# A hybrid diffusion trunk: the hyena branch's short convolutions and one branch's merged add on GpSimd instead of VectorE

## What was changed

GpSimd takes the `short` steps, each now one scaled copy with bias, two scaled copies into a scratch tile and four shifted additions instead of four fused multiply-adds, since the scaled copy and the addition are separate instructions there. The scratch tile `short_t` is the storage of `folds`, which the folds overwrite afterwards. GpSimd also adds the second gated branch (`i == 1`) to `merged`; VectorE still multiplies by the gate and writes the product into one of two buffers, and no longer adds it. A new semaphore lets the first `conv` step wait for the convolutions. Both new pieces of work follow the order of steps on GpSimd, so the folds come after the adds of the second branch.

```diff
@@ -366,6 +366,7 @@
         areaO = sb("areaO", [P, 8 * T])
         tiny = sb("tiny", [P, 32])
         folds = sb("folds", [P, 2, 2, P])
+        short_t = folds[:, :, :, :].rearrange("p b s c -> p (b s c)")[:, 0:T]
 
         with nc.sbuf_tensor("g_hi", [P, C, T], F32R) as g_hi, nc.sbuf_tensor("g_lo", [P, C, T], F32R) as g_lo:
             pass
@@ -472,6 +473,7 @@
         osq_ready, onorm_ready = sem("osq_ready"), sem("onorm_ready")
         merged_done, th_ready = sem("merged_done"), sem("th_ready")
         y_ready, spec_mm, spec_ready, conv_mm = sem("y_ready"), sem("spec_mm"), sem("spec_ready"), sem("conv_mm")
+        short_ready, pool_order = sem("short_ready"), sem("pool_order")
         fold_ready, parts_ready = sem("fold_ready"), sem("parts_ready")
         out_done, kv_out, y_fin = sem("out_done"), sem("kv_out"), sem("y_fin")
 
@@ -1189,10 +1191,9 @@
                                 dve.wait_ge(merged_done, a - 1)
 
                         dve.scalar_tensor_tensor(dst, ths[i][:, n % 2, :], 1.0, ps_br[:, 0:T], ALU.add, ALU.mult).then_inc(drained, 1)
-                        if i:
+                        if i > 1:
                             dve.wait_ge(drained, at + 1)
-                            if a:
-                                dve.wait_ge(merged_done, a)
+                            dve.wait_ge(merged_done, a)
                             dve.tensor_tensor(merged[:, n, :], merged[:, n, :], dst, ALU.add).then_inc(merged_done, 1)
                     elif kind == "merged":
                         if step[1] == 0:
@@ -1315,18 +1316,6 @@
                         blk = step[1]
                         dve.wait_ge(o_hi_ready, 8 * l + out_pair(3, blk) + 1)
                         dve.tensor_tensor(o_lo[:, buf(3), blk, :], sub_n, o_hi[:, buf(3), blk, :].bitcast(F32), ALU.subtract).then_inc(o_lo_ready, 1)
-                    elif kind == "short":
-                        j = step[1]
-                        z, u = hy[:, j, :], hy[:, j + 1, :]
-                        w0, w1, w2, b = (vcol(V_SHORT + 24 * l + 4 * j + i) for i in range(4))
-                        dve.wait_ge(drained, p.n0 + 16 + j + 1)
-                        link(dve.tensor_scalar(z, u, w1, b, ALU.mult, ALU.add))
-                        for w, shift in ((w0, -1), (w2, 1)):
-                            for t0, t1 in GROUPS:
-                                a0, a1 = (t0 + 1, t1) if shift < 0 else (t0, t1 - 1)
-                                link(dve.scalar_tensor_tensor(z[:, a0:a1], u[:, a0 + shift:a1 + shift], w, z[:, a0:a1], ALU.mult, ALU.add))
-                        if j in (0, 1):
-                            dve.memset(tiny[:, 28:29], 0.0).then_inc(y_ready, 1)
                     elif kind == "spectrum":
                         _, o, fc = step
                         q = 6 * l + 3 * o + fc
@@ -1344,6 +1333,8 @@
                         _, o, blk = step
                         y, gate = hy[:, blk, :], hy[:, 2 + 2 * o + blk, :]
                         dve.wait_ge(conv_mm, 4 * l + 2 * o + blk + 1)
+                        if o + blk == 0:
+                            dve.wait_ge(short_ready, l + 1)
                         skip, ps = vcol(V_SKIP + 4 * l + 2 * o + blk), (ps_s, ps_o)[blk]
                         order[0] += 1
                         dve.scalar_tensor_tensor(y[:, 0:2 * P], y[:, 0:2 * P], skip, ps[:, 0:2 * P], ALU.mult, ALU.add).then_inc(dve_order, 1)
@@ -1377,6 +1368,13 @@
 
         @block.gpsimd
         def _(pool):
+            order = [0]
+
+            def link(ins):
+                order[0] += 1
+                ins.then_inc(pool_order, 1)
+                pool.wait_ge(pool_order, order[0])
+
             def up(p):
                 with pool.Fori(0, p.iters) as i:
                     for s in range(2):
@@ -1445,6 +1443,26 @@
 
                         pool.wait_ge(kv_out, 16 * 6 * (l + 1))
                         pool.dma_start(late, consts[:, K_LATE:K_ALL]).then_inc(late_in, 16)
+                    elif step[:2] == ("gate", 1):
+                        n = step[2]
+                        pool.wait_ge(drained, p.n0 + FUSED0 + C + n + 1)
+                        pool.tensor_tensor(merged[:, n, :], merged[:, n, :], v_all[:, 3 + n % 2, :], ALU.add).then_inc(merged_done, 1)
+                    elif step[0] == "short":
+                        j = step[1]
+                        z, u = hy[:, j, :], hy[:, j + 1, :]
+                        w0, w1, w2, b = (vcol(V_SHORT + 24 * l + 4 * j + i) for i in range(4))
+                        pool.wait_ge(drained, p.n0 + 16 + j + 1)
+                        link(pool.tensor_scalar(z, u, w1, b, ALU.mult, ALU.add))
+                        for w, shift in ((w0, -1), (w2, 1)):
+                            link(pool.tensor_scalar(short_t, u, w, None, ALU.mult))
+                            for g, (t0, t1) in enumerate(GROUPS):
+                                a0, a1 = (t0 + 1, t1) if shift < 0 else (t0, t1 - 1)
+                                ins = pool.tensor_tensor(z[:, a0:a1], z[:, a0:a1], short_t[:, a0 + shift:a1 + shift], ALU.add)
+                                link(ins)
+                        if j in (0, 1):
+                            pool.memset(tiny[:, 31:32], 0.0).then_inc(y_ready, 1)
+                        if j == 5:
+                            pool.memset(tiny[:, 31:32], 0.0).then_inc(short_ready, 1)
                     elif step[0] == "rope":
                         j = step[1]
                         tgt, turned = rope_of(j), swapped[:, j, :]
```

## What the kernel has to compute

```python
def hyena(u, lp):
    B, L, _ = u.shape
    w = lp['hy_short_w']
    up = jnp.pad(u, ((0, 0), (1, 1), (0, 0)))
    z = up[:, :L] * w[0] + up[:, 1:L + 1] * w[1] + up[:, 2:] * w[2] + lp['hy_short_b']
    v, x1, x2 = jnp.split(z, 3, axis=-1)
    filt_f = jnp.fft.rfft(hyena_filters(L, lp), axis=0)
    y = v.astype(F32)
    for o, gate in enumerate((x1, x2)):
        yf = jnp.fft.rfft(y, n=2 * L, axis=1)
        conv = jnp.fft.irfft(yf * filt_f[None, :, o], n=2 * L, axis=1)[:, :L]
        y = gate.astype(F32) * (conv + lp['hy_skip'][o].astype(F32) * y)
    return y.astype(u.dtype)

def token_mixing(h, lp, l, ctx_cache):
    ...
    branches = (from_heads(a_o), from_heads(b_o), c_o, from_heads(d_o))
    gates = jax.nn.sigmoid(gate_in.reshape(B, L, N_BRANCH, D_MODEL))
    merged = gates[:, :, 0] * (branches[0] @ lp['w_branch'][0])
    for i in range(1, N_BRANCH):
        merged = merged + gates[:, :, i] * (branches[i] @ lp['w_branch'][i])
    return merged @ lp['w_out'], ctx_out
```

## Baseline

| what | measured |
|---|---|
| time, median of 3 runs | 1952.43 us (1952.23 to 1955.13) |
| the profiled execution: its time, its span | 1955.13 us, 1953.3 us |
| TensorE busy, share of the span | 1894.8 us, 97% |
| VectorE busy | 1455.7 us, 75% |
| ScalarE busy | 793.1 us, 41% |
| GpSimd busy | 319.6 us, 16% |
| chain that ended last, by engine | PE 89%, DVE 7%, ACT 2% |
| VectorE's short convolutions, 440 to 700 us (one layer) | 2.8 us (6 of L1323) and 5.8 and 4.2 us (24 of L1327) |
| VectorE's merged add out of the two buffers of the second and third branch, same stretch | 16 of L1196, 569 ns each |
| TensorE, VectorE, GpSimd busy, 480 to 520 us | 39.07, 33.70, 0.00 us |
| the same, 560 to 600 us | 36.05, 26.49, 5.76 us; granted clock 0.91 |

### One profiled run, no edit

One profiled execution on the slowest core, in us unless ns is written; L12 is line 12 of the kernel. 1 busy time (PEld: TensorE's weight loads), 2 busy tenths in 40 slices (PEclk: granted clock), 3 DMA queues, 4 the chain that ended last, 5 costly groups with the idle time before them and its releaser, 6 DMA issues.

```text
span 1953.3 us, 28879 instructions
## 1 busy us (share of the span) xinstructions
PE 1894.8 (97%) x10900; PEld 1817.2 (93%) x10900; DVE 1455.7 (75%) x2459; ACT 793.1 (41%) x1317; POOL 319.6 (16%) x297
## 2 busy tenths in 40 slices
PE   6999999899989999999999999989999999999998
PEld 4999999788879999999999999978888899999998
DVE  4899888778767568888888788877787766774444
ACT  4323236334552453332453333543455434433333
POOL 3201004241002021010231010322400112110002
PEclk8999999999989999999999999989999999999998
DMA  8777763332222356666475656432323234543332
GB/s 328 266 243 239 225 215 132 132 95 98 90 74 94 118 188 198 211 199 215 162 246 190 208 179 220 162 126 87 119 68 106 78 109 151 194 140 126 122 129 76
DMA packets 82959, 310.50 MB, mean 159 GB/s; under 512 B 9460, under 2 KB 10890, under 8 KB 82080
## 3 DMA queue, kind: packets, MB, share of 16 engines
q1 hardware_dynamic: 80064, 298.64, 46.1%
q0 software_dynamic: 2784, 10.41, 1.6%
HBM read 306.13 MB, written 2.88 MB: 158 GB/s over the span
## 4 chain that ended last, share of the span: by engine, by line
PE 89%; DVE 7%; ACT 2%; issue 1%; DMA 0%; POOL 0%; SPq 0%; DVEq 0%; ACTq 0%; POOLq 0%
PE bank L1507 50%; PE ps_att L1507 28%; PE ps_br L1507 3%; DVE lo L896 1%; PE ps_att L1753 1%; PE ps_o L1780 1%; PE ps_att L1523 1%; PE ps_att L1762 1%; DVE tiny L1280 1%; ACT pr L827 0%; DMA areaG<-w_ada 0%; ACT hi L630 0%; PE ps_att L1721 0%; PE ps_o L1721 0%; DVE areaG L1327 0%
## 5 line engine op out<-in xcount | busy, mean ns | idle before, releaser
L630 ACT ACTIVATE hi<-raw 128x1024 fp32r<-128x1024 f32 (+1 forms) x396 | 431.2, 1092 | 588.5 <-PE bank L1507 324.7
L896 DVE TENSOR_TENSOR lo<-raw,hi 128x1024 fp32r<-128x1024 f32 (+1 forms) x396 | 522.7, 1323 | 64.0 <-ACT hi L630 63.6
L1507 PE MATMUL bank<-h_hi,hi 128*128 128x384 f32 (+1 forms) x1536 | 534.4, 348 | 15.6 <-issue 7.3
L1507 PE MATMUL bank<-h_hi,lo 128*128 128x384 f32 (+1 forms) x1536 | 521.4, 339 | 0.0
L1507 PE MATMUL bank<-h_lo,hi 128*128 128x384 f32 (+1 forms) x1536 | 521.1, 339 | 0.0
L1507 PEld LDWEIGHTS bank<-h_hi,hi 128*128 128x128 f32 x1536 | 292.5, 190 | 39.0 <-issue 27.3
L1507 PEld LDWEIGHTS bank<-h_lo,hi 128*128 128x128 f32 x1536 | 292.7, 191 | 0.6
L1507 PEld LDWEIGHTS bank<-h_hi,lo 128*128 128x128 f32 x1536 | 292.1, 190 | 0.0
L1387 POOL TENSOR_TENSOR g_lo<-areaF,g_hi 128x384 f32 x88 | 108.6, 1234 | 875.5 <-ACT g_hi L721 875.5
L1507 PE MATMUL ps_att<-h_hi,hi 128*128 128x386 f32 (+1 forms) x736 | 248.7, 338 | 1.0 <-DVE lo L896 1.0
L1507 PE MATMUL ps_att<-h_hi,lo 128*128 128x386 f32 (+1 forms) x736 | 248.3, 337 | 0.0
(11 more groups left out here) (272 smaller groups left out, 2495.1 us busy)
## 6 DMA issues: line engine op xcount, KB each, us to landing
raw<-w_main SPq DMA_DIRECT2D x332, 512.0 KB, 4.0
areaM<-w_ada SPq DMA_DIRECT2D x132, 512.0 KB, 3.4
raw<-w_fused SPq DMA_DIRECT2D x64, 640.0 KB, 3.9
areaG<-w_ada SPq DMA_DIRECT2D x12, 512.0 KB, 9.8
areaO<-c_rep SPq DMA_DIRECT2D x3, 1024.0 KB, 6.3
areaE<-bias POOLq DMA_DIRECT2D x2, 1024.0 KB, 6.2
x<-x_in SPq DMA_DIRECT2D x1, 1536.0 KB, 7.6
y_out<-areaM SPq DMA_DIRECT2D x8, 192.0 KB, 2.0
```

The lines of the kernel that those rows point to most:

```text
L630: act.activation(hi[:, slot, 0:width(base)], raw[:, slot, 0:width(base)], ACT.Copy).then_inc(hi_ready, 1)
L896: dve.tensor_tensor(lo[:, slot, 0:w], raw[:, slot, 0:w], hi[:, slot, 0:w].bitcast(F32), ALU.subtract).then_inc(lo_ready, 1)
L1507: last = pe.matmul(dst, wt[:, slot, w], ac[:, c, 0:cols], start=c == 0 and k == 0, stop=c == chunks - 1 and k == 2)
```

## Measured

Change in run time: +0.95%.

| | before | changed |
|---|---|---|
| median | 1953.20 us (1952.23 to 1955.13, 4 runs) | 1971.62 us (1969.26 to 1972.24, 4 runs) |
| span of the profiled execution | 1953.3 us | 1970.0 us |
| TensorE, VectorE, GpSimd busy | 1894.8, 1455.7, 319.6 us | 1900.0, 1440.6, 425.4 us |

The ratio is 1.0095 (1.0083 to 1.0107): slower by 18.4 us, where 1954.5 us and a range up to 1961 us were forecast. VectorE lost only 15.1 us of busy time, though about 2 x 17.3 us of work was taken from it; GpSimd's busy time grew by 105.8 us.

What follows compares the result with a forecast made beforehand. TensorE was taken to bound the mixing stage; two layers gain 6 us and lose 5.6 us, plus 2 us for contention and a lower clock: 1954.5 us. Range 1947 to 1961 us; faster 0.25, same 0.38, slower 0.37.

Steps and rivals of the forecast that it cites:

- The loss before the transposes: First hyena transposes: folds behind GpSimd's last second-branch merged add make TensorE wait to about 584.3 us, 2.8 us later per layer.
- The clock behind the wait: TensorE behind the new gap before the hyena transposes: a lower clock, sharing 2 us in all with contention.
- The gain before the gates: First gates: without VectorE's short convolutions ahead of them, TensorE's 1.9 us of waits there vanish in each layer.
- The gain from the adds: Differential attention: two merged adds of 0.56 us leave the chain to the late transpose, about 1.1 us per layer.
- Contention: GpSimd's convolutions, estimated 40 us per layer, may slow VectorE a little; shares 2 us in all with the lower clock.
- Above 1960 us: Slower case: GpSimd much slower than estimated, so its adds hold the gates; above 1960 us.
- About 1946 us: Faster case: shorter stall before the differential-attention transpose spares the half-clock stretch, some 2.5 us per layer, folds' wait partly absorbed.

## Looking back

### Why the prediction was wrong

The forecast was 1954.5 us, no change to speak of; the kernel took 1971.62 us, 18.4 us more than before. The main cause of the loss is an order on GpSimd that the change created: the folds, which the first hyena transposes on TensorE read, now stand behind the last merged add of the second branch. With nothing but the folds moved ahead of the adds the kernel took 1958.20 us, so 13.4 us of the loss went; with only the adds on GpSimd it took 1966.01 us, 12.9 us more than before. The other 5 to 6 us come from GpSimd's convolutions, which hold VectorE up beside them: with the convolutions alone on GpSimd the kernel took 1959.25 us, and with them left out on both engines 1953.13 us.

Term by term, the forecast took 6 us of gain, 5.6 us of waiting and 2 us for contention and the clock together. The gain was not there; the waiting was 8.0 us, the slow clock behind it 4.9 us, and the convolutions' contention 6.2 us. These make 19.1 us, where 18.4 us were measured. (From the median before, 1952.43 us, the forecast's own terms add up to 1954.0 us and not 1954.5 us, which changes nothing.)

**The loss before the transposes: right place, too small.** The prediction found the order and put the wait at 2.8 us per layer. It was 4.0 us. The add took 1.0 us (1.2 were assumed), but the first fold 2.4 us, not the 0.9 us taken from a trace in which the folds ran early. At the new place VectorE's low split ran at the same time, from 584.65 us for 1.74 us, and the fold ended 0.3 us after it. A duration measured in one place was carried to another with another neighbour.

**The clock behind the wait: twice the miss of the wait itself.** For it and for all contention only 2 us were added. The granted clock fell to about half of full speed while TensorE stood still (it was 0.52 from 585 to 592 us), and the next 6 transposes and 12 matmuls took 5.23 us instead of the 2.78 us that they take with the folds early. That is 2.45 us per layer, so one wait costs 6.5 us and the two layers 12.9 us.

**The gain before the gates: not there.** The prediction expected 1.9 us of TensorE's waits on the gates to vanish in each layer, since the convolutions stand ahead of the first gates. With the convolutions left out on both engines the kernel took 1953.13 us, ratio 0.9999 (0.9990 to 1.0009), and that wait was still 1.6 us. In the kernel before, a convolution filled time in which VectorE would have waited for the next scores of TensorE anyway: the first ended 1.0 us before those scores were there, the second at 469.77 us, 0.1 us after the last of their matmuls. Without the convolutions VectorE waited 3.3 us instead of 1.0 us for the first scores. A piece that lies on the chain can have another wait just as long behind it, and then shortening it is worth nothing.

**The gain from the adds: given back on the spot.** Two adds of 0.56 us were to leave the path to a late transpose of the differential attention. They did, but GpSimd's adds now ran beside the next VectorE instructions of that path. VectorE before (start, duration):

```profile
554.74 2.88 DVE L896 TENSOR_TENSOR lo<-raw,hi 128x1280 fp32r<-128x1280 f32 x2
...
566.04 0.42 DVE L1296 TENSOR_SCALAR pr<-pr,tiny 128x384 f32<-128x384 f32 x1
```

VectorE after, the same two instructions:

```profile
555.60 3.71 DVE L898 TENSOR_TENSOR lo<-raw,hi 128x1280 fp32r<-128x1280 f32 x2
...
567.14 1.21 DVE L1297 TENSOR_SCALAR pr<-pr,tiny 128x384 f32<-128x384 f32 x1
```

and GpSimd's adds after:

```profile
555.76 2.20 POOL L1449 TENSOR_TENSOR areaM<-areaM,areaG 128x384 f32<-128x384 f32 x1 [10.56 <-DVE areaG L1193]
...
567.12 1.02 POOL L1449 TENSOR_TENSOR areaM<-areaM,areaG 128x384 f32<-128x384 f32 x1 [9.15 <-DVE areaG L1193]
```

The pair of splits grew by 0.83 us and the scaling by 0.79 us: each of these two adds cost VectorE more on GpSimd than the 0.56 us it saved. TensorE's waits before those transposes stayed at 2.4 us in the first layer (2.8 us in the second, 2.4 before). With the folds early and both pieces of work on GpSimd the kernel took 1958.20 us, with the convolutions alone 1959.25 us, so the adds' move by itself is worth at most about 1 us, within the spread of the runs.

**Contention: named, but not priced.** That GpSimd's convolutions "may slow VectorE a little" had a share in the 2 us; it came to 6.2 us with the convolutions alone on GpSimd (1959.25 us). They ran back to back for about 42 us in the first layer (447 to 489 us), in the middle of VectorE's chain of small operations that leads from the scores to the gate. The Trainium skill, "SBUF — State Buffer", section "Who interferes with whom", says that VectorE and GpSimd share one pair of ports as an exclusive lock, which a VectorE instruction meets when it has two SBUF inputs, beside a GpSimd instruction that reads SBUF, or runs in a two-port mode, and that the later one is blocked until the other ends. The traces agree: a subtraction of two SBUF tensors that started 0.05 us after the merged add took 1.36 us instead of 0.55 us, the fold's second half, 0.45 us long before, took 1.70 us and ended 0.3 us after the split that was running when it started, and the reduction with a single PSUM input kept its 558 ns. In the window attention, beside the convolutions, the scaling went from 421 to 558 ns and an operation of 128x1 from 160 to 260 ns.

**Neither of the other ways that were named came about.** Above 1960 us was to come from adds so late that they hold the gates. GpSimd had its convolutions done at 489 us, 35 us before its first add at 524 us. About 1946 us was to come from sparing TensorE the half-clock stretch behind the late transposes of the differential attention. It was still there: the granted clock was 0.53 from 568 to 575 us before and 0.58 from 568 to 576 us after.

What stays open: the 0.7 us between the sum of the two partial runs (19.1 us) and the whole (18.4 us) lie within the spread of the runs; and 0.8 us of the convolutions' 6.1 us is not found in a named wait.

### What to carry to other kernels

Work moved to an idle engine goes into that engine's queue: look for what already stands behind the new place and who waits for it, here two small folds that had always been early. Price the moved work and its neighbours as if the two engines took turns, as VectorE and GpSimd did here (a subtraction went from 0.55 to 1.36 us, a scaling from 0.42 to 1.21 us). Where the trace shows a slow-clock stretch behind a TensorE wait, add one to a new wait of that length: here 2.45 us on top of 4.0 us. Before counting a gain from a piece on the chain, ask what its engine would wait for next if the piece were gone; leaving it out altogether takes one run.

### What the runs showed of the hardware

- In a 4.0 us stop of TensorE (582.80 to 586.81 us) the granted clock fell to about half of full speed. It was 0.52 from 585 to 592 us, at a price of 2.45 us behind the stop, and 1.00 from 592 to 599 us. With the stop gone it was 1.00 there.
- On GpSimd, scaling a 128x384 tile by a column took 1.25 us in the median of 24, while scaling and adding a bias in one instruction took 0.66 us in the median of 12 (spans on GpSimd are rough; from one start to the next the lines below give 1.33 and 0.76 us). The scaled copies were the largest part of the convolutions: 39.2 us in both layers, 1635 ns each on average. Why the simpler one is slower was not tried. The lines are of GpSimd's timeline of the changed kernel:

```profile
457.12 1.25 POOL L1457 TENSOR_SCALAR folds<-areaG,vv 128x384 f32<-128x384 f32 x1
458.45 1.28 POOL L1460 TENSOR_TENSOR areaG<-areaG,folds 128x127 f32<-128x127 f32 x2
...
462.43 0.67 POOL L1455 TENSOR_SCALAR areaG<-areaG,vv 128x384 f32<-128x384 f32 x1
463.19 1.25 POOL L1457 TENSOR_SCALAR folds<-areaG,vv 128x384 f32<-128x384 f32 x1
```

- GpSimd's merged add took about 1.0 us where it ran alone or started first, and 2.2 us where a low split of VectorE was already running. Where the add started first, VectorE's instruction was the long one: the scaling that began 0.02 us after the add at 567.12 us took 1.21 us instead of 0.42 us.
